# First tile's last 32 expert-row sums on TensorE, with the last 18 of those rows gathered in turns with the second tile's first rows

**Trace summary.** How to read it: one execution, slowest core, us unless ns; L and a number is a source line. 1 busy time by engine, 2 the same in 40 slices (tenths; PEclk the granted TensorE clock), 3 DMA queues, 4 the chain that set the end, 5 groups by cost and what they waited for, 6 DMA issues and landing times.

```text
span 2983.1 us, 20843 instructions
## 1 busy us (share of the span) xinstructions
PE 2318.4 (78%) x7823; PEld 1382.1 (46%) x7823; DVE 1824.3 (61%) x1913; ACT 798.0 (27%) x1003; POOL 706.6 (24%) x522
## 2 busy tenths in 40 slices
PE   6989999979879787699889887976887002777775
PEld 5877777867765335243333334565432001222222
DVE  5868888866667747443333335488366997444545
ACT  4767777755552103010000001222110001000100
POOL 0000000000000115111111111277114287454553
PEclk9999999989989999999999998956999556999998
DMA  6968999977377999999999999898989899999998
GB/s 251 359 268 330 369 372 359 377 261 270 115 279 299 411 379 364 421 422 422 421 422 421 421 416 376 317 349 326 391 340 412 332 396 422 422 422 422 422 422 338
DMA packets 160881, 1084.05 MB, mean 363 GB/s; under 512 B 17404, under 2 KB 25628, under 8 KB 32269
## 3 DMA queue, kind: packets, MB, share of 16 engines
q1 hardware_dynamic: 86844, 545.55, 47.1%
q0 software_dynamic: 73936, 537.17, 44.4%
HBM read 1080.51 MB, written 2.15 MB: 363 GB/s over the span
## 4 chain that ended last, share of the span: by engine, by line
DMA 41%; PE 32%; DVE 13%; POOL 4%; ACT 4%; issue 4%; SPq 0%; DVEq 0%; ACTq 0%
DMA ring<-in_weights_dram 17%; PE ps L577 14%; DMA row<-in_peer_v_dram,expert 12%; PE ps L563 7%; DMA kv_mem<-in_weights_dram 6%; DMA row<-in_peer_u_dram,expert 4%; DVE w_lo L1424 4%; POOL row L2050 3%; PE ps L1007 3%; PE ps L568 3%; DVE resid L1570 3%; ACT w_hi L1021 2%; DMA work<-in_weights_dram 2%; DVE row L1544 2%; PE ps L542 1%
## 5 line engine op out<-in xcount | busy, mean ns | idle before, releaser
L1544 DVE CUSTOM_DVE_ANT_0 row<-row,xn 128x2048 f32<-128x2048 f32 x215 | 490.4, 2290 | 511.8 <-PE ps L577 338.0
L2050 POOL DMA_INDIRECT row<-in_peer_u_dram,expert x215 | 263.0, 1223 | 1540.3 <-PE ps L577 906.2
L577 PE MATMUL ps<-ring,act 128*128 128x512 f32 (+2 forms) x1072 | 480.0, 599 | 54.5 <-DMA ring<-in_weights_dram 52.5
L1424 DVE TENSOR_TENSOR w_lo<-ring,w_hi 128x2048 fp32r<-128x2048 f32 (+2 forms) x196 | 436.0, 2228 | 115.7 <-ACT w_hi L1021 79.1
L2050 POOL DMA_INDIRECT row<-in_peer_v_dram,expert x201 | 305.2, 1519 | 538.1 <-DVE resid L1570 342.5
L1570 DVE SCALAR_TENSOR_TENSOR resid<-row,route,resid 128x2048 f32<-128x2048 f32 x132 | 310.1, 2349 | 197.6 <-PE ps L577 128.1
L1021 ACT ACTIVATE w_hi<-ring 128x2048 fp32r<-128x2048 f32 (+2 forms) x196 | 366.1, 1868 | 186.8 <-DMA ring<-in_weights_dram 136.0
L577 PEld LDWEIGHTS ps<-ring,act 128*128 128x128 f32 x1072 | 202.2, 194 | 310.3 <-issue 223.0
L1007 PE MATMUL ps<-row,act 128*128 128x512 f32 x552 | 259.6, 614 | 96.5 <-DMA row<-in_peer_v_dram,expert 95.2
L1007 PE MATMUL ps<-ring,act 128*128 128x512 f32 x296 | 140.7, 620 | 246.8 <-ACT act L1104 203.3
L563 PE MATMUL ps<-w_hi,act_hi 128*128 128x512 f32 (+1 forms) x752 | 216.2, 410 | 15.9 <-ACT w_hi L1021 10.7
(11 more groups left out here) (211 smaller groups left out, 2506.4 us busy)
## 6 DMA issues: line engine op xcount, KB each, us to landing
ring<-in_weights_dram SPq DMA_DIRECT2D x334, 1024.0 KB, 7.3
resid<-in_weights_dram SPq DMA_DIRECT2D x56, 1024.0 KB, 7.0
kv_mem<-in_weights_dram SPq DMA_DIRECT2D x56, 1024.0 KB, 23.7
work<-in_weights_dram SPq DMA_DIRECT2D x22, 1024.0 KB, 23.6
hid<-in_weights_dram SPq DMA_DIRECT2D x12, 1024.0 KB, 10.1
ring<-in_weights_dram SPq DMA_DIRECT2D x14, 816.0 KB, 8.9
kv_mem<-bias_rows SPq DMA_DIRECT2D x4, 1024.0 KB, 13.7
row<-in_peer_u_dram,expert POOLq DMA_INDIRECT x215, 12.2
```

Of the source, the lines that this page charges most:

```text
L577: mm = e.matmul(ps[bank][:, :m], x[:, k, :], landed(n)[:, at + c:at + c + m], start=begin, stop=ends and k == ks[-1][0], **nochk)
L1424: e.tensor_tensor(unit(w_lo, n), landed(n), unit(w_hi, n).bitcast(F32), ALU.subtract).then_inc(*lo_split.tick(n))
L1544: e.tensor_tensor_reduce(out=row[:, :], in0=row[:, :], in1=xn[:, :], scale=1.0, scalar=0.0, op0=ALU.mult, op1=ALU.add, accum_out=hidden[:, ...
L2050: e.indirect_dma_start(rows[s][:, :], None, tables[which], bass.IndirectOffsetOnAxis(ap=expert[:, t, j:j + 1], axis=0)).then_inc(row_in[s] ...
```

**Timings so far.**

- time, median of 3 runs: 2996.53 us (2991.83 to 3001.85)
- the profiled execution's own time: 2984.85 us, span 2983.1 us
- busy over the span: PE 78%, DVE 61%, ACT 27%, POOL 24%
- mean HBM traffic over the span: 363 GB/s
- slot sum on VectorE (L1570): 132 of 2349 ns
- dot product on VectorE (L1544, into `row`): 215 of 2290 ns
- matmul of a slot sum (L1007, out of `row`): 552 of 614 ns

**Reference program.**

```python
def peer(xn, wq, subkeys, u, v):
    q = (xt @ wq).reshape(T, PEER_HEADS, 2, PEER_QDIM // 2)
    s1 = jnp.einsum('thd,nd->thn', q[:, :, 0], subkeys[0])
    s2 = jnp.einsum('thd,nd->thn', q[:, :, 1], subkeys[1])
    v1, i1 = lax.top_k(s1, PEER_TOPK)
    v2, i2 = lax.top_k(s2, PEER_TOPK)
    cand = (v1[..., :, None] + v2[..., None, :]).reshape(T, PEER_HEADS, PEER_TOPK * PEER_TOPK)
    sc, ci = lax.top_k(cand, PEER_TOPK)
    ...
    idx = e1 * PEER_NKEYS + e2
    gate = jax.nn.softmax(sc, axis=-1)
    ...
        h = jax.nn.gelu(jnp.einsum('cd,chkd->chk', xc, u[ic]))
        return jnp.einsum('chk,chkd->cd', gc * h, v[ic])
```

**Modification.** The list of first-tile rows for TensorE becomes all of 96 to 127 (32 rows, where it was the 16 odd ones). Gathers of the last 18 `v` rows of the first tile (110 to 127) alternate with those of the second tile's first 18 `u` rows, a `u` row first. The PSUM banks of the first tile are added behind the second tile's dot product 32 instead of 24. VectorE's own program order is otherwise the same.

```diff
-        AHEAD = HS + 8
-        PE_TILES = [[j for j in range(96, SLOTS) if j % 2], [j for j in range(SLOTS - 4) if j < SLOTS - AHEAD or j % 2]]
+        AHEAD, IN_TURNS = HS + 8, 18
+        PE_TILES = [list(range(96, SLOTS)), [j for j in range(SLOTS - 4) if j < SLOTS - AHEAD or j % 2]]
...
-        row_order = [(t, which, j) for t in range(TT) for which, j in slot_order[t]]
+
+        first_rows, second_rows = ([(t, which, j) for which, j in slot_order[t]] for t in range(TT))
+        row_order = first_rows[:-IN_TURNS] + [row for pair in zip(second_rows, first_rows[-IN_TURNS:]) for row in pair]
+        row_order += second_rows[IN_TURNS:]
...
-                if (which, j) == (0, 24):
+                if (which, j) == (0, 32):
                     add_banks(0)
```

**Forecast.** From about 2400 us on the prediction took the kernel to be bound by transfers at 422 GB/s. Recovering 20 us and losing 9 us made 11 us off the end: 2985 us, range 2972 to 3000 us.

**Effect.** Faster: a run takes 0.73% less time than it did.

Five runs of the kernel after have a median of 2968.52 us (2960.68 to 2983.43), beside 2994.1 us (2989.46 to 3001.85) for five runs of the kernel before. The ratio is 0.9927, with a 95% interval of 0.990 to 0.9954: about 22 us faster, with 14 to 30 us in the interval. The profiled executions stand at 2984.85 us before and 2968.52 us after, 16.3 us apart (spans 2983.1 and 2966.6 us).

What follows compares the result with a forecast made beforehand.

Steps and rivals of the forecast that it cites:

- the dry stretch: From 2340 to 2400 us before, traffic of 341, 252 and 253 GB/s loses about 20 us; most should be recovered.
- pairs of a second-tile and a first-tile row: Gathers in turns: 4.96 us a pair, against TensorE's 3.67 and VectorE's about 4.05 us, should keep the queue full.
- the 4.05 us that the prediction allowed for: In the pairs, VectorE was to need about 4.05 us per dot product with routing steps, below 4.96 us a pair.
- the line of first-tile rows on TensorE: Rows 96 to 109 in a line: 51 us on TensorE against 35 us of transfers; 5 to 8 us lost.
- The price: Transfer time lost ahead of the gain, in TensorE's line and the five-buffer pairs; 9 us in the sum.
- pairs that have only five buffers: Where the pairs still have only five buffers, 1 to 3 us more were to be lost.
- the 11 us of the sum: Forecast gain at the end of the kernel: 20 us recovered less 9 us lost.
- The way to the other side: TensorE's sums stay at 5.24 us in the 14-row line: 22 us more, 3007 us; slower by over 0.3% had 0.11.
- the first one or two rows: At the start of TensorE's line, the first one or two rows were to take nearer 5.24 us than 3.67 us.

**Why the prediction was right, and where a term was off.**

**The main cause.** The kernel after is faster because transfers no longer stall while VectorE does the second half of the second tile's routing (its choice of experts). Before, the four routing steps behind each of the second tile's dot products put these 3.5 to 6.3 us apart, where they come every 2.2 us without such steps and a gather needs 2.48 us of transfer, in a stretch in which no other engine had rows to use up; traffic fell to 341, 252 and 253 GB/s for 60 us (about 20 us of transfer lost at 422 GB/s), and the stage behind it, at 422 GB/s up to shortly before the end, could not make that up. After, 18 of those dot products stand beside 18 sums of TensorE; a pair takes 4.97 us of transfer, which leaves room for the routing, and the same windows hold 422 GB/s. That this is the cause is shown by the kernel before with nothing changed but the place of the routing steps, most of them put where VectorE had waited 2.6 to 3.4 us for each row anyway: 0.994 of the time before (0.9919 to 0.996), about as much as the whole change gave (0.9927, 0.990 to 0.9954).

**The relief of VectorE is not the cause.** With the 32 sums on TensorE but the gathers in the old order the kernel was slower than before, 1.0041 (1.0021 to 1.006). With the gathers in turns but the old 16 rows on TensorE it was faster, 0.9953 (0.9932 to 0.9973). The longer list of TensorE rows serves the turns: it brings the first half of the second tile's choice of experts forward, from 2261 to 2247 us, so that its rows can be gathered in turns without waiting for it; in the kernel with the turns but the old list the first such gather waited 6.20 us for the choice. How much time the list adds to the turns is not shown, since the intervals with it and without it overlap; the profiled stage behind the last transposes is 3.3 us shorter with it. The PSUM banks of the first tile, added behind dot product 32 instead of 24, were not moved by themselves; the kernel before with only the routing moved gains without that.

**What the prediction had right.** It put the gain down to the dry stretch (2340 to 2400 us before), and held that pairs of a second-tile and a first-tile row would keep the queue full, so that most of the 20 us would be recovered; from 2300 us on the kernel after moves 420 to 424 GB/s until shortly before the end, so all of it was. VectorE kept the pace although its last dot products with routing steps stand 6.1 and 6.3 us apart, more than the 4.05 us that the prediction allowed for; the gathers from 2300 us on have eight buffers. It also said that the line of first-tile rows on TensorE would cost transfer time, and it does: traffic falls to 371, 340 and 383 GB/s from 2240 to 2300 us.

**How near the forecast came.** It was 2985 us, 11 us faster than before, within 2972 to 3000 us. The ratio of 0.9927 makes 2974.7 us of the 2996.53 us on which the forecast stood, inside that range and 22 us faster, nearly twice the forecast gain; the median of the kernel after, 2968.52 us, lies 3.5 us below the range. So the way and the mechanism came true, and the size was forecast too small.

**The term that was off.** The price was put at 9 us (5 to 8 us for the line of rows on TensorE, 1 to 3 us for pairs that have only five buffers). From the windows it is 4.6 us. Lost are 2.4 + 3.9 = 6.3 us from 2240 to 2280 us, most of it in the line, which ends at 2273.5 us, and 1.9 us from 2280 to 2300 us, among the pairs that were gathered over five buffers (from 2257 to 2297 us). Against these 8.2 us stand the 1.3 us that the kernel before lost from 2240 to 2300 us too (413, 415 and 411 GB/s), and 2.3 us won from 2220 to 2240 us, where traffic rose from 265 to 314 GB/s. The prediction allowed for the first, but had the second at nothing: TensorE gives back the buffer of row 96 and those behind it sooner than VectorE, which had fitted its sums between routing steps. The dry stretch was worth 20.6 us: 19.9 us from 2340 to 2400 us, and 0.7 us from 2400 to 2420 us, where the kernel before moved 408 GB/s. So 20.6 - 4.6 = 16.0 us stands against the 11 us of the sum, and the profiles show 15.1 us behind the last transposes. That buffers have a part in the price is seen in one profiled execution of the kernel after with eight of them from the line on: the stretch to the end became 8.6 us shorter, about half of it from 2220 to 2240 us, while a part of the line (2265.58 to 2285.58 us there) stayed at 344 GB/s.

**What stays open.** The medians differ by more than the two profiled executions, 25.6 us (22 us by the ratio) against 16.3 us. The profiled pair lies inside the interval of 14 to 30 us, and single runs of the kernel after spread over 23 us. Ahead of the last transposes all six kernels do the same work, and yet these start anywhere from 2213.6 to 2224.6 us, so that scatter alone can be as large as the rest; nothing here says whether it is all of it.

**The way to the other side did not open.** It was that TensorE would stay slow in its line, at 5.24 us a row, and lose 22 us. The first four rows took 15.67 us together: 5.4 us for one and 3.43 us for each of the others, by an estimate from the 3.43 us of a row in an unbroken line. The granted clock was 0.68 from 2220 to 2225 us, a mean of the two levels (1.2 and 2.4 GHz), and 1.00 (2.4 GHz) from 2225 us on; the next eleven rows took 38.01 us, 3.46 us each. So about one row was slow, as the sum of the prediction had it ("the first one or two rows"). TensorE had been idle for 2.48 us ahead of the line, and for 6.14 us ahead of the row of 5.24 us in the kernel before.

**Two regimes, and the full rate.** The Trainium skill, in "Perfetto Trace Analysis" under "Optimization Strategy", says that a kernel can have several regimes with different most-contended engines, and that interleaving these may help. This case's traces agree: with the gathers in the old order and all 32 sums on TensorE, a stretch with TensorE busy for 20.00 of 20 us and VectorE for none is followed by one with VectorE busy for 19.4 of 20 us and TensorE for none, and mixing them as the change does takes the time from 1.0041 to 0.9927 of that of before. In "DMA: Bandwidth & Descriptors", section "Bandwidth", the Trainium skill gives 425 GB/s for one core that moves 16 MB; the 422 GB/s that the full queue holds here for over 450 us agree.

**What to carry to other kernels.**

Where the last stage is bound by transfers, count what the queue lost ahead of it, in microseconds at the full rate: here that accounted for the differences between the ends of six kernels within 2 us, while the busy time of VectorE pointed the wrong way. A busy engine is not by itself the cost; ask which of its work stands between a used buffer and the next gather, and move that work to where the engine waits, before moving sums to another engine. Where two engines use rows up at different speeds, try to gather their rows in turns, so that a pair of rows takes longer to land than either engine needs: here 4.97 us a pair, against 3.67 us for TensorE.

**What was not expected of the hardware.**

TensorE's sum of one row takes 3.67 us in the records when it stands alone, and 3.43 us in the middle of an unbroken line (gathers are released every 3.43 us in the kernel with all 32 sums on TensorE and the old order of gathers, as in the two lines of its timeline of POOL below); here durations of single rows overstate a line by 7%.

```profile
2310.33 0.94 POOL L2052 DMA_INDIRECT row<-in_peer_v_dram,expert  x1 [2.50 <-PE ps L1009]
2313.76 0.94 POOL L2052 DMA_INDIRECT row<-in_peer_v_dram,expert  x1 [2.50 <-PE ps L1009]
```

In the kernel after, where gather follows gather behind 2364 us, one gather of 1 MB mostly keeps GpSimd busy for 1.91 to 2.19 us; in the line of TensorE's rows, from 2229 to 2257 us, most take 0.94 us. The rate of transfers alone does not decide it: from 2300 to 2360 us, at the same 422 GB/s, gathers of 0.94 us alternate with ones of about 1.5 us. No run here shows why.
